# Chunked delta-rule recurrence on 8 cores: a turn-by-turn order rewritten as two interleaved streams with 64-column levels

## The chip, the cores and the metric

One Trainium2 chip, 8 cores, one program on all of them. The metric is the device time of the slowest core in microseconds. Each core has TensorE (PE), VectorE (DVE), ScalarE (ACT), GpSimd (POOL) and a queue for transfers (SP). The engines run their own instruction lists in order and wait for each other by semaphores.

## The reference

One step of a hybrid decoder trunk for a prompt of 2048 tokens and 8 samples of 8 tokens. What matters here is the time mixing of 12 heads of 64:

```python
def step(s, inp):
    r_t, w_t, k_t, v_t, kk_t, a_t = inp
    sa = jnp.einsum('bhvk,bhk->bhv', s, -kk_t)
    s = (s * w_t[:, :, None, :] + sa[..., None] * (kk_t * a_t)[:, :, None, :]
         + v_t[..., None] * k_t[:, :, None, :])
    return s, jnp.einsum('bhvk,bhk->bhv', s, r_t)
```

Around it stand a normalised projection (before) and the output projection with a gated feed-forward part (behind).

## The kernel before, in words

Three phases run one after the other. `phase_a` projects all tokens and stores the features. `phase_b` (lines 437 to 1379) is the recurrence, and the only phase that the change touches. `phase_c` does the output and feed-forward products for the core's own 256 tokens and its sample. Every core gets its tokens at the end of a window of 2048, so each runs the state over all chunks, and outputs only for the last two and the sample.

`phase_b` works in turns t = 0 to 17: 16 chunks of 128 tokens (t < NT), the sample with 8 (t = 16) and one closing turn. Chunks from NPRE = 14 are full (`full(t)`): they have outputs. In a turn stand, for chunk t: transposes of values and keys (L1116, L1120, L1126), products of decayed keys with keys, written through triangular masks by `copy_predicated` (L1146, L1154; L920 to L926), then the inverse of a 128x128 triangular matrix per head. The inverse is built in half precision by doubling: five levels (`levels`) of a product `ph` with `t16` (L1287), its masking on VectorE (L955), two products with `tt16` (L1299 and L1305, the second being the transpose), and copies of both by ScalarE and VectorE (L785, L789, L959). A sixth level joins the two blocks of 64 (L1285). Twelve heads go in three groups of four. The residual (L1312 to L1314), its copy (L974) and one more product (L1229, L983) refine the inverse to `tt`.

For chunk t-1 (q) the turn holds `inner` (L1317), `solve` (L1326), `states` (L1347) and, if it has outputs, `attend`, `gate` and `mixed`. For chunk t+1 it holds the head: `head_sums`, `head_rates`, `head_decays`, `spread_norms` on TensorE, `head_decay` and `head` on ScalarE, `key_squares`, `key_norms`, `keys` on GpSimd. All this shares the eight PSUM banks pA to pD. The order is written out by hand, each engine's list for itself, with waits on counts. `keep_clock` (L1087) issues matmuls on zeros, nine in a turn (L1204, L1231). Every turn ends with a drain of each engine, and the next starts with

```python
for e, s in turn.items():
    if e != me and t:
        eng.wait_ge(s, done(t - 1))
```

(L568; for SP and GpSimd). The tile m3 is cleared at L880, ahead of the constants' arrival.

Of the kernel before, what the change touches and what calls it, by code (L numbers as in the profile page):

```python
# [29 lines left out]
P = 128  # L30
# [406 lines left out]
def phase_b(nc, io, dr, spent):  # L437
    with ExitStack() as ctx:
# [8 lines left out]
        lvl, w1 = m.sb("lvl", [P, 5, P]), m.sb("w1", [P, P])  # L447
# [5 lines left out]
        hka, cka = m.sb("hka", [P, RB]), m.sb("cka", [P, RB])  # L453
# [4 lines left out]
        zeros = m.sb("zeros", [P, 512], F16)  # L458
# [6 lines left out]
        kn = m.sb("kn", [P, RB, P])  # L465
        sq = m.sb("sq", [P, RB, P])
# [33 lines left out]
        turn = {e: m.sem(f"turn_{e}") for e in ("pe", "act", "dve", "pool")}  # L500
        S = {x: m.sem(x) for x in (
# [9 lines left out]
        def bank16(g, n):  # L511
            return (pB, pB, pC)[g][0:n, g % 2].bitcast(F16)[:, 0:512].rearrange("p (h t) -> p h t", h=4)[:, :, 0:n]
# [23 lines left out]
        levels = lambda n: range(6) if n == P else range(2)  # L536
        joins = lambda l: l == 5
        NL = 6
        lix = lambda t, l, g: (t * NL + l) * 3 + g
        ACT_TTC, DVE_TTC = (0, 2), (1,)  # L540
        pair = lambda t, l, g: (pC, pA)[lix(t, l, g) % 2]
        top, low = slice(0, HB), slice(HB, P)

        def ttc_wait(eng, t, l, g):

            if g in ACT_TTC:
                eng.wait_ge(S["ttc"], done((t * NL + l) * len(ACT_TTC) + ACT_TTC.index(g)))
            else:
                eng.wait_ge(S["ttd"], done((t * NL + l) * len(DVE_TTC) + DVE_TTC.index(g)))

        def product(t, l, g, n):

            hs, p = slice(4 * g, 4 * g + 4), bank(pair(t, l, g), 0, P)
            return (p[low, :, top], t16[low, hs, top]) if joins(l) else (p[0:n, :, 0:n], t16[0:n, hs, 0:n])

        def transposed(t, l, g, n):
            hs, p = slice(4 * g, 4 * g + 4), bank(pair(t, l, g), 1, P)
            return (p[top, :, low], tt16[top, hs, low]) if joins(l) else (p[0:n, :, 0:n], tt16[0:n, hs, 0:n])
# [5 lines left out]


        early = lambda t: not full(t - 1)

        def begin(eng, me, t):  # L568

            for e, s in turn.items():  # L570
                if e != me and t:
                    eng.wait_ge(s, done(t - 1))

        def turns(body):
            for t in range(NT + 2):
                body(t, t % 2, size(t) if t <= NT else 0)

# [7 lines left out]
        def _(sp):  # L585
            sp.dma_start(fm[:, STATE[0]:19], dr["fm"][:, STATE[0]:19, 0:P]).then_inc(f_in, 16)
# [4 lines left out]
            for name, dst in CONSTS:  # L591
                sp.dma_start(dst[:], io[name]).then_inc(cons, 16)

            def body(t, u, n):
                begin(sp, "sp", t)
                if full(t) and t < NT:
                    sp.dma_start(uf[:, u], dr["fm"][:, NSH:NFM, t * P - HIST:t * P + P]).then_inc(u_in[fx(t)], 16)
                if t == NT:
                    sp.dma_start(ufs[:, :, HIST:], dr["fm"][:, NSH:NFM, SEQ:TT]).then_inc(u_in[2], 16)
                    sp.dma_start(ufs[:, :, 0:HIST], io["pool0"]).then_inc(u_in[2], 16)  # L600
                    sp.wait_ge(u_in[1], landed(0))
                    sp.dma_start(io["o_poolp"], uf[:, (NT - 1) % 2, :, P:P + HIST]).then_inc(keep_st, 16)
                    sp.wait_ge(u_in[2], landed(1))
                    sp.dma_start(io["o_pools"], ufs[:, :, TS:TS + HIST]).then_inc(keep_st, 16)
                if t < NT:

                    for r in ("vt", "a", "kq", "tw", "km"):
                        sp.wait_ge(S[r], done(t))
                    if full(t):
                        for r in ("re", "rkp", "tg"):  # L610
                            sp.wait_ge(S[r], done(fx(t)))
                    nn, f0, f1 = size(t + 1), 0 if full(t + 1) else STATE[0], NSH if full(t + 1) else 19
                    sp.dma_start(fm[:, f0:f1, 0:nn], dr["fm"][:, f0:f1, (t + 1) * P:(t + 1) * P + nn]).then_inc(f_in, 16)
                q = t - 1
                if q >= 0 and full(q):
# [4 lines left out]
                if t == NT:  # L620
                    sp.wait_ge(S["sn"], done(NT - 1))
# [4 lines left out]
            turns(body)  # L626
# [4 lines left out]
        def _(pool):  # L631
            pool.memset(mhalf[:], -0.5).then_inc(S["const_set"], 1)
            pool.memset(gneps[:], GN_EPS).then_inc(S["const_set"], 1)
            pool.wait_ge(S["const_set"], done(1))
            pool.wait_ge(first_in, landed(NFIRST - 1))

            def body(t, u, n):
                if t == 0:
                    key_squares(0)
                    key_norms(0)  # L640
                    keys(0)
                    pool.wait_ge(cons, landed(NCONST - 1))
                begin(pool, "pool", t)
                q, u2, n2 = t - 1, 1 - u, size(t - 1)
                outputs = q >= 0 and full(q)
                if outputs:
                    mix_windows(q, u2, n2)
                if n and full(t):
                    pool.wait_ge(S["km"], done(t))
                    pool.tensor_tensor(sq[:, :, 0:n], fm[:, 0:RB, 0:n], km[:, :, 0:n], ALU.mult).then_inc(S["rkp"], 1)  # L650
                if outputs:
                    pool.wait_ge(S["u"], done(q))
                    pool.wait_ge(S["bonc"], done(fx(q)))
                    pool.tensor_tensor(heads(xu[:, 0], n2), heads(vt[:, u2], n2),
                                       bon[0:n2, u2, :, None].broadcast_to([n2, H, HD]), ALU.mult).then_inc(S["bv"], 1)
                    pool.wait_ge(S["bv"], done(fx(q)))
                    pool.tensor_tensor(xu[0:n2, 0], xu[0:n2, 0], lnb[0:n2], ALU.add).then_inc(S["lb"], 1)
                    pool.wait_ge(S["var"], done(fx(q)))
                    pool.tensor_tensor(mv[0:n2, 2], mv[0:n2, 2], gneps[0:n2], ALU.add).then_inc(S["veps"], 1)
                    pool.wait_ge(S["veps"], done(fx(q)))  # L660
                    pool.tensor_tensor(mv[0:n2, 3], mv[0:n2, 2], mhalf[0:n2], ALU.pow).then_inc(S["rs"], 1)
                if n:
                    for g in range(2):
                        first_level(t, g, n)
                    for g in range(3):
                        low_part(t, g, n)
                if q >= 0:
                    carry_state(q, u2, n2)
                if outputs:
                    pool.wait_ge(S["onr"], done(fx(q)))  # L670
                    pool.tensor_tensor(on[0:n2], on[0:n2], lnw[0:n2], ALU.mult).then_inc(S["lw"], 1)
                    pool.wait_ge(S["lw"], done(fx(q)))
                    pool.wait_ge(S["lb"], done(fx(q)))
                    pool.tensor_tensor(on[0:n2], on[0:n2], xu[0:n2, 0], ALU.add).then_inc(S["onb"], 1)
                if t < NT:
                    key_squares(t + 1)
                    key_norms(t + 1)
                    keys(t + 1)
                pool.drain().then_inc(turn["pool"], 1)
# [1131 lines left out]
```

## Time and profile before

| | us |
|---|---|
| three runs, median (lowest, highest) | 1675.39 (1666.87, 1678.66) |
| profiled execution | 1665.24 |
| its span on the slowest core | 1663.4 |
| spans of the eight cores | 1652.5 to 1663.4 |
| busy: PE, DVE, ACT, POOL | 1415.1, 1026.9, 672.0, 404.4 |

All rows are of one profiled execution on its slowest core. A matmul in single precision shows as two records. Two instructions of one engine can overlap in the records, since the next starts before the last has drained; start to start is what one costs its engine. PEclk is the granted share of 2.4 GHz.

### The profile page before, as it was taken

What the parts mean: (1) busy time and instruction counts of PE and PEld (TensorE: products, weight loads), DVE (VectorE), ACT (ScalarE), POOL (GpSimd) and SP (SyncE); (2) the same over time, 40 slices, a digit from 0 to 9 for tenths busy, and PEclk for the clock granted to TensorE, in tenths of its full rate; (3) what the DMA queues carried; (4) which work ended last, traced back from release to release, by engine and by line L of the source; (5) the groups of instructions that cost most, each with busy time, mean ns of one, the idle gap of its engine ahead of it and who ended that gap; (6) DMA issues with size and microseconds to landing.
All of it is one profiled execution on the core that took longest, in us unless ns stands there. A gap on an engine that the chain in (4) does not pass through costs nothing. (4 is left out here: it accounts for less than half of the span.)

```text
span 1663.4 us, 31567 instructions; the slowest of 8 cores (1652.5 to 1663.4 us)
## 1 busy us (share of the span) xinstructions
PE 1415.1 (85%) x12863; PEld 1291.8 (78%) x12863; DVE 1026.9 (62%) x2021; ACT 672.0 (40%) x1267; POOL 404.4 (24%) x314
## 2 busy tenths in 40 slices
PE   6989999999468888888888888888968646899996
PEld 5989999999457777777777777776757426799996
DVE  5655555794367777776767777777653215667742
ACT  4110101233055556655555566653432103544441
POOL 2100000364133332333333323333432220100001
PEclk9989999999779999999999999999977557899998
DMA  5521222274400000000000000011001118446650
GB/s 166 179 76 48 86 67 71 78 187 130 114 22 22 22 22 22 20 4 22 22 22 22 22 22 13 11 33 36 7 1 28 31 40 289 127 154 180 203 187 27
DMA packets 87918, 117.89 MB, mean 71 GB/s; under 512 B 15392, under 2 KB 71200, under 8 KB 87648
## 3 DMA queue, kind: packets, MB, share of 16 engines
q1 hardware_dynamic: 87776, 115.88, 23.5%
q8 instruction: 104, 1.70, 0.4%
q14 instruction: 38, 0.31, 0.1%
HBM read 95.09 MB, written 20.77 MB: 70 GB/s over the span
## 5 line engine op out<-in xcount | busy, mean ns | idle before, releaser
L63 PE MATMUL a_pp<-a_xh,a_wh 128*128 128x384 f32 (+2 forms) x824 | 264.3, 321 | 16.8 <-DVE a_wl L182 12.6
L64 PE MATMUL a_pp<-a_xl,a_wh 128*128 128x384 f32 (+2 forms) x824 | 262.7, 319 | 0.0
L65 PE MATMUL a_pp<-a_xh,a_wl 128*128 128x384 f32 (+2 forms) x824 | 262.4, 318 | 0.0
L955 DVE TENSOR_TENSOR b_x<-b_pB,b_lvl 128x512 f16<-128x512 f32 (+1 forms) x246 | 157.6, 674 | 72.1 <-PE b_pB L1287 70.6
L63 PEld LDWEIGHTS a_pp<-a_xh,a_wh 128*128 128x128 f32 x824 | 159.6, 194 | 17.9 <-issue 12.6
L64 PEld LDWEIGHTS a_pp<-a_xl,a_wh 128*128 128x128 f32 x824 | 159.4, 193 | 0.0
L65 PEld LDWEIGHTS a_pp<-a_xh,a_wl 128*128 128x128 f32 x824 | 159.3, 193 | 0.0
L1549 DVE TENSOR_TENSOR c_wl<-c_wraw,c_wh 128x1024 fp32r<-128x1024 f32 (+1 forms) x76 | 99.5, 1309 | 62.3 <-ACT c_wh L1506 60.3
L1287 PE MATMUL b_pB<-b_t,b_ph 128*128 128x128 f16 (+1 forms) x984 | 92.3, 219 | 46.9 <-DVE b_x L955 25.5
L1506 ACT ACTIVATE c_wh<-c_wraw 128x1024 fp32r<-128x1024 f32 (+1 forms) x76 | 85.7, 1128 | 106.0 <-PE c_pb L65 34.8
L1287 PEld LDWEIGHTS b_pB<-b_t,b_ph 128*128 128x128 f16 (+1 forms) x984 | 59.4, 97 | 75.6 <-DVE b_x L955 39.1
L785 ACT ACTIVATE b_t<-b_pA 128x512 f16<-128x512 f32 (+1 forms) x147 | 80.8, 549 | 69.3 <-PE b_pA L1299 66.0
L785 ACT ACTIVATE b_t<-b_pC 128x512 f16<-128x512 f32 (+1 forms) x147 | 85.1, 579 | 55.9 <-PE b_pC L1299 55.9
L364 DVE SCALAR_TENSOR_TENSOR a_out<-a_dif,a_mu,a_raw 128x384 f32<-128x384 f32 (+2 forms) x85 | 72.0, 846 | 36.1 <-DMA s_fm<-a_out 28.0
L63 PE MATMUL c_pa<-c_o,c_wh 128*128 128x264 f32 x224 | 67.9, 303 | 29.2 <-DMA c_o<-s_o 17.8
L716 POOL TENSOR_TENSOR b_rn<-b_rn,b_mhalf 128x12 f32<-128x12 f32 (+1 forms) x17 | 38.5, 2267 | 192.0 <-DVE b_rn L994 192.0
L182 POOL TENSOR_TENSOR a_wl<-a_wraw,a_wh 128x1024 fp32r<-128x1024 f32 x29 | 72.2, 2509 | 50.6 <-ACT a_wh L178 50.5
L685 POOL TENSOR_TENSOR b_tt<-b_ph,b_w 128x512 f16<-128x512 f16 (+1 forms) x34 | 37.6, 1107 | 147.0 <-DVE b_ph L932 147.0
L249 POOL TENSOR_TENSOR a_rstd<-a_rstd,a_mhalf 128x3 f32<-128x3 f32 x6 | 6.0, 992 | 268.4 <-DVE a_rstd L321 268.4
L178 ACT ACTIVATE a_wh<-a_wraw 128x1024 fp32r<-128x1024 f32 x38 | 39.4, 1055 | 73.1 <-DMA a_wraw<-in_w_in 69.9
L1486 POOL TENSOR_TENSOR c_rstd<-c_rstd,c_mhalf 128x3 f32<-128x3 f32 x3 | 2.6, 856 | 271.2 <-DVE c_rstd L1566 271.2
L63 PEld LDWEIGHTS c_pa<-c_o,c_wh 128*128 128x128 f32 x224 | 44.5, 199 | 30.7 <-issue 29.7
(268 smaller groups left out, 3992.6 us busy)
## 6 DMA issues: line engine op xcount, KB each, us to landing
c_wraw<-in_w_ffn_in SPq DMA_DIRECT2D x44, 512.0 KB, 3.6
a_wraw<-in_w_in SPq DMA_DIRECT2D x38, 512.0 KB, 5.3
b_fm<-s_fm SPq DMA_DIRECT2D x14, 832.0 KB, 5.6
c_wraw<-in_w_ffn_out SPq DMA_DIRECT2D x16, 704.0 KB, 4.3
s_fm<-a_out SPq DMA_DIRECT2D x52, 192.0 KB, 1.9
a_xraw<-in_xT SPq DMA_DIRECT2D x16, 384.0 KB, 7.6
s_fm<-a_out SPq DMA_DIRECT2D x33, 128.0 KB, 1.9
c_wraw<-in_w_branch SPq DMA_DIRECT2D x8, 512.0 KB, 12.5
```

Of the source, the lines that this page charges most:

```text
L63: pe.matmul(out, lhs[0], rhs[0], start=first, stop=False)
L64: pe.matmul(out, lhs[0], rhs[1], start=False, stop=False)
L65: return pe.matmul(out, lhs[1], rhs[0], start=False, stop=last)
L178: act.activation(slot(i)[0], wraw[:, i % NWRAW], ACT.Copy).then_inc(wh_done, 1)
L182: eng.tensor_tensor(slot(i)[1], wraw[:, i % NWRAW], slot(i)[0].bitcast(F32), ALU.subtract).then_inc(sem, 1)
L364: dve.scalar_tensor_tensor(out[:, b, 0:w], dif[:, 0:w], mu[:, s:s + 1], raw[:, b, 1:1 + w], ALU.mult, ALU.add).then_inc(mixed_done, 1)
L716: pool.tensor_tensor(rn[0:n, 1], rn[0:n, 0], mhalf[0:n], ALU.pow).then_inc(S["rn"], 1)
L785: act.activation(dst, src, ACT.Copy).then_inc(S["tc"], 1)
L955: dve.tensor_tensor(x16[0:n, hs, 0:n], bank(pB, g % 2, n), lb, ALU.mult).then_inc(S["xm"], 1)
L1287: mm = pe.matmul(o[0:n, 0:n], ph[0:n, k, 0:n], t16[0:n, k, 0:n], start=True, stop=True)
L1506: act.activation(wh[:, i % NSPLIT, 0:width(i)], wraw[:, i % NRAW, 0:width(i)], ACT.Copy).then_inc(wh_done, 1)
L1549: dve.tensor_tensor(wl[:, i % NSPLIT, 0:width(i)], wraw[:, i % NRAW, 0:width(i)], wh[:, i % NSPLIT, 0:width(i)].bitcast(F32), ALU.subtract ...
```

## The change

`phase_b` is rewritten; its arithmetic stays, apart from scalings that move between factors. Barriers, `turn` and `keep_clock` are gone. A turn now consists of 15 slots (5 levels, 3 groups), each followed by `meanwhile`, and of `between`. Three things change in kind:
- Levels work on the two blocks of 64 tokens alone, with 64-column matmuls; the product and its transpose lie in one bank, and ScalarE copies both with one instruction (the last level with two). `tt` is one tile, not two.
- In `meanwhile` stand the whole head of t+1 (now in pA), `solve` and `states` of t-1, and for chunks without outputs half of `inner` of t itself.
- In `between` stand the join, the masks of t+1 (all in pA, where they used pA and pB), the rest of `inner`, residual and refinement, and the first inverse of t+1. The rounding of `lT` to `ph` and the copy to `tt` move from VectorE to ScalarE, the identity being added by a matmul.

TensorE, the core of the diff:

```diff
+            def second_products(t, l, g):
+                n = size(t)
+                pe.wait_ge(S["xm"], done(lix(t, l, g)))
+                if 3 * l + g >= 2:
+                    pe.wait_ge(S["tc"], done(lix(t, l, g) - 2))
+                o, w = second64(l, g), min(n, HB)
+                for h in range(4):
+                    for r in blocks(n):
+                        pe.matmul(o[r, 0, h, 0:w], inv64[r, g, 1, h, 0:w], x64[r, 4 * g + h, 0:w], start=True, stop=True)
+                        mm = pe.matmul(o[r, 1, h, 0:w], x64[r, 4 * g + h, 0:w], inv64[r, g, 1, h, 0:w], start=True, stop=True)
+                mm.then_inc(S["tp"], 1)
...
+            def meanwhile(t, l, g):
+                q, outputs, ahead = t - 1, t - 1 >= NPRE, t < NT
+                if ahead:
+                    if (l, g) == (0, 0):
+                        key_sums(t + 1)
+                    if (l, g) == (0, 1):
+                        decay_in(t + 1)
+                    if (l, g) == (1, 1):
+                        rates(t + 1)
+                    if (l, g) == (2, 1):
+                        decays(t + 1)
+                    if (l, g) == (3, 1):
+                        spread_norms(t + 1)
+                if q >= 0:
+                    if (l, g) == (0, 2):
+                        solve(q, range(0, 6))
+                    if (l, g) == (1, 0):
+                        solve(q, range(6, H))
+                if outputs:
+                    if (l, g) in ((1, 2), (2, 0), (2, 2)):
+                        a = 4 * ((1, 2), (2, 0), (2, 2)).index((l, g))
+                        attend(q, range(a, a + 4))
+                    if (l, g) == (3, 2):
+                        states(q, range(RB))
+                    if (l, g) == (4, 1) and ahead:
+                        values(t + 1)
+                    if (l, g) == (4, 2):
+                        gate(q)
+                else:
+                    if q >= 0 and (l, g) == (2, 0):
+                        states(q, range(0, 3))
+                    if q >= 0 and (l, g) == (2, 2):
+                        states(q, range(3, RB))
+                    if (l, g) == (3, 2):
+                        values(t + 1)
+                    if (l, g) == (4, 2):
+                        inner_waits(t)
+                        inner(t, range(0, 6))
+
+            def between(t):
...
+                if joins(t):
+                    first_product(t, JOIN, 2)
+                    join(t, 0)
+                if ahead:
+                    all_masked(t + 1)
+                    masked(t + 1, 0)
+                if joins(t):
+                    join(t, 1)
+                    join(t, 2)
+                if not outputs and t <= NT:
+                    inner(t, range(6, H))
+                if t <= NT:
+                    residual(t, 0)
+                    residual(t, 1)
+                if ahead:
+                    masked(t + 1, 1)
+                if t <= NT:
+                    refine(t, 0)
+                    residual(t, 2)
+                    refine(t, 1)
+                    refine(t, 2)
+                if ahead:
+                    first_inverse(t + 1, 0)
+                if outputs:
+                    mixed(q)
+                if ahead:
+                    masked(t + 1, 2)
+                if outputs and t <= NT:
+                    inner_waits(t)
+                    inner(t, range(0, H))
+                if ahead:
+                    kept_keys(t + 1)
+                    first_inverse(t + 1, 1)
+                    kept_rates(t + 1)
+                    first_inverse(t + 1, 2)
```

VectorE in the slots, and the clear of m3, now behind the head of chunk 0:

```diff
+                if ahead:
+                    if (l, g) == (0, 1):
+                        sums(t + 1)
+                    if (l, g) == (1, 0):
+                        log_decay(t + 1)
+                    if (l, g) == (1, 2):
+                        inverse_norms(t + 1)
+                    if (l, g) == (2, 1):
+                        rate_keys(t + 1)
+                    if (l, g) == (3, 2):
+                        unit_keys(t + 1)
+                    if (l, g) == (4, 0):
+                        rated(t + 1)
+                    if (l, g) == (4, 2):
+                        decayed(t + 1)
+                if q >= 0 and not outputs and (l, g) == (3, 0):
+                    take_state(q)
...
+                if t <= NT and (l, g) == ((4, 2) if outputs else (4, 1)):
+                    scale_state(t)
...
+            decayed(0)
+            dve.memset(inv[:], 0.0).then_inc(S["m3z"], 1)
+            dve.memset(m3[:], 0.0).then_inc(S["m3z"], 1)
```

ScalarE has `tanh_in` at (0, 0), `decay_in` at (0, 2), `take` of u at (1, 1), `rates` at (1, 2) and (2, 0), the two `decays` (exp) at (2, 2) and (3, 0), `values` at (4, 0). In `between` GpSimd takes `low_part` 0, `key_norms(t+1)`, `low_part` 1 and 2, then `carry_state`, `rated_keys`, `decayed_keys` and `key_squares(t+2)`.

## Rows read from the trace of the kernel before

**Rows 1.** The page's first line.
```profile
span 1663.4 us, 31567 instructions; the slowest of 8 cores (1652.5 to 1663.4 us)
```

**Rows 2.** Windows by stage: us, then busy of PE, PEld, DVE, ACT, POOL, PEclk, DMA share, GB/s.
```profile
432.40:480.40 48.00, 18.82 (x121) 15.77 (x122) 25.74 (x37) 13.30 (x30) 14.42 (x12) 0.64 0.40 102
480.40:1130.50 650.10, 567.29 (x6602) 487.09 (x6603) 474.32 (x872) 381.88 (x792) 219.71 (x150) 0.99 0.08 19
1130.50:1362.10 231.60, 171.90 (x1560) 138.18 (x1557) 106.65 (x270) 65.26 (x151) 75.65 (x86) 0.76 0.08 18
```

**Rows 3.** Timeline of ACT, line 767: start, duration, engine, instruction, idle before it.
```profile
655.42 0.81 ACT L767 ACTIVATE b_vt<-b_pC 128x768 f32<-128x768 f32 x1 [3.51 <-PE b_pC L1095]
702.41 0.81 ACT L767 ACTIVATE b_vt<-b_pC 128x768 f32<-128x768 f32 x1 [3.52 <-PE b_pC L1095]
751.03 0.81 ACT L767 ACTIVATE b_vt<-b_pC 128x768 f32<-128x768 f32 x1 [5.14 <-PE b_pC L1095]
1130.55 0.81 ACT L767 ACTIVATE b_vt<-b_pC 128x768 f32<-128x768 f32 x1 [3.50 <-PE b_pC L1095]
1188.46 0.81 ACT L767 ACTIVATE b_vt<-b_pC 128x768 f32<-128x768 f32 x1 [3.51 <-PE b_pC L1095]
```

**Rows 4.** Windows: one turn, and two stretches of 2 us in the turn from 702.4.
```profile
608.45:655.42 46.97, 40.94 (x483) 35.17 (x482) 34.62 (x66) 27.61 (x57) 16.00 (x11) 1.00 0.08 20
...
744.00:746.00 2.00, 0.76 (x7) 0.45 (x7) 2.00 (x5) 1.89 (x5) 1.38 (x1) 1.00 0.00 0
...
748.00:750.00 2.00, 2.00 (x12) 2.00 (x12) 1.97 (x3) 0.00 (x0) 0.00 (x0) 0.50 0.00 0
```

**Rows 5.** Timeline of PE: full-size matmuls, then 64x64 ones and the next full-size one.
```profile
677.02 0.39 PE L1299 MATMUL b_pC<-b_x,b_tt 128*128 128x128 f16 x4
677.24 0.39 PE L1305 MATMUL b_pC<-b_tt,b_x 128*128 128x128 f16 x4
...
689.63 0.21 PE L1299 MATMUL b_pC<-b_x,b_tt 64*64 64x64 f16 x1
689.65 0.21 PE L1305 MATMUL b_pC<-b_tt,b_x 64*64 64x64 f16 x1
...
689.89 0.60 PE L1090 MATMUL b_pD<-b_zeros,b_ident 128*128 128x512 f16 x2
```

**Rows 6.** Groups of one turn, shapes apart: count | busy us, mean ns | idle before.
```profile
L955 DVE TENSOR_TENSOR b_x<-b_pB,b_lvl 128x512 f16<-128x512 f32 x15 | 9.8, 686 | 2.6 <-PE b_pB L1287 2.5
...
L785 ACT ACTIVATE b_t<-b_pC 128x512 f16<-128x512 f32 x8 | 4.9, 613 | 1.3 <-PE b_pC L1299 1.3
...
L1322 PE MATMUL b_pD<-b_vt,b_m 128*128 128x64 f32 x24 | 3.3, 262 | 0.0
...
L1333 PE MATMUL b_pD<-b_xu,b_tt 128*128 128x64 f32 x24 | 2.9, 277 | 0.0
...
L1321 PE MATMUL b_pD<-b_sc,b_ar 128*128 128x128 f32 x12 | 2.6, 299 | 0.2 <-issue 0.2
...
L1354 PE MATMUL b_pD<-b_xu,b_bet 128*128 128x128 f32 x12 | 2.4, 279 | 0.0
...
L907 DVE TENSOR_TENSOR b_be<-b_be,b_em 128x768 f32<-128x768 f32 x2 | 1.9, 959 | 0.1
...
L925 DVE COPY_PREDICATED b_lT<-b_mask,b_pA 128x256 f32<-128x256 uint32 x4 | 1.8, 442 | 3.9 <-issue 3.3 <-PE b_pA L1154 0.5
...
L830 ACT ACTIVATE b_ic<-b_pD,b_hbicl 128x128 f32<-128x128 f32 x6 | 1.7, 375 | 0.8 <-PE b_pD L1264 0.8
...
L1264 PE MATMUL b_pD<-b_fm,b_wiclr 64*128 64x128 f32 x12 | 1.6, 280 | 0.0
```

**Rows 7.** Timeline of the opening, VectorE.
```profile
438.08 7.74 DVE L880 MEMSET b_m<- 128x9216 f32 x1 [1.98 <-issue]
```

**Rows 8.** Waits of PE in the tail (total, times, longest), and GpSimd's timeline there.
```profile
PE b_pB L1179 <- POOL b_tt L685: 16.7, 3, 9.1
...
1231.13 1.80 POOL L671 TENSOR_TENSOR b_on<-b_on,b_lnw 128x768 f32<-128x768 f32 x1
```

More of the change, by code:

```diff
@@ L563, in phase_b @@
         step0 = lambda t: H // 2 * min(t, NPRE) + H * max(t - NPRE, 0)
[L566 to L576, printed above, removed]
+        third = lambda t, g: range(steps(t) // 3 * g, steps(t) // 3 * (g + 1))
+        SLOTS = [(l, g) for l in range(5) for g in range(3)]
         FIRST = (("kk", kk), ("ka", ka), ("bicl", bicl), ("hsel", hsel), ("ident", ident), ("wdec", wdec), ("trip", trip))
@@ L631, in _ @@
         def _(pool):
[L632 to L679, printed above, removed]
@@ L849, in take, with decays @@
-            def take(q, n2, i, made, kept):
+                for b in bs:
+                    ins = act.activation(ic[:, b, 0:n], blk(pA, b, n), ACT.Tanh, scale=0.5, bias=hbicl[:, b:b + 1])
+                if bs[-1] == RB - 1:
+                    ins.then_inc(S["tha"], 1)
+            def decays(t, out, sign, sem):
+                n, u = size(t), t % 2
+                act.wait_ge(S["c"], done(t))
+                if sem == "ep":
+                    act.wait_ge(S["sn"], done(t - 3))
+                    last = pA[:, :, 0:3 * (P + 1)].rearrange("p c (b w) -> p c b w", b=3)[:, :, :, n]
+                    act.activation(dend[:, t % 3].rearrange("p (c b) -> p c b", c=2), last, ACT.Exp).then_inc(S["de"], 1)
+                for c in range(2):
+                    sums = pA[:, c, 0:3 * (P + 1)].rearrange("p (b w) -> p b w", b=3)[:, :, 0:n + 1]
+                    ins = act.activation(out[:, u, 3 * c:3 * c + 3, 0:n + 1], sums, ACT.Exp, scale=sign)
+                ins.then_inc(S[sem], 1)
@@ L850, in take @@
+            def take(q, i, made, kept):
+                n2 = size(q)
                 act.wait_ge(S[made], done(q))
@@ L871, in _ @@
+            decay_in(0)
+            rates(0, range(RB))
+            decays(0, ep, 1.0, "ep")
+            decays(0, em, -1.0, "em")
+            values(0)
+            kept_keys(0)
+            kept_rates(0)
+            for g in range(3):
+                rounded(0, g)
+            for t in range(NT + 2):
+                for l, g in SLOTS:
+                    if l < levels(t):
+                        level(t, l, g)
+                    meanwhile(t, l, g)
+                between(t)
         @block.vector
@@ new lines, in _ @@
+            pe.wait_ge(first_in, landed(NFIRST - 1))
+            pe.wait_ge(S["zeroed"], done(4))
+            pe.wait_ge(S["hb"], done(3))
+            key_sums(0)
+            decay_in(0)
+            rates(0)
+            decays(0)
+            spread_norms(0)
+            values(0)
+            kept_keys(0)
+            kept_rates(0)
+            pe.wait_ge(cons, landed(NCONST - 1))
+            all_masked(0)
+            for g in range(3):
+                masked(0, g)
+            for g in range(3):
+                first_inverse(0, g)
@@ new lines, in _ @@
+            for t in range(NT + 2):
+                if t <= NT:
+                    for g in range(2):
+                        first_product(t, 0, g)
+                for l, g in SLOTS:
+                    if l < levels(t):
+                        if g == 0:
+                            first_product(t, l, 2)
+                        second_products(t, l, g)
+                        if g and (l + 1 < levels(t) or joins(t)):
+                            first_product(t, l + 1, g - 1)
+                    meanwhile(t, l, g)
+                between(t)
```

1085 lines of the change are left out of this document (586 added, 499 removed), and 4 rows, old and new, of the table S.

## The prediction

> **What bounds the kernel now.** I read the page first, then the stretches by stage, then one turn of the recurrence engine by engine. The span is 1663.4 us [rows 1]. Its middle is phase B, which nothing overlaps: it starts at 432.4 and its last store is issued at 1362.1, 929.7 us, and the change is in it alone. Cut by stage, it has an opening of 48 us, a long even part of 650 us at a clock of 0.99, and a tail of 232 us with TensorE busy for three quarters at a clock of 0.76 [rows 2]. The even part is a repeated turn: the copy of the values at L767 starts at 655.42 and again at 702.41, so a turn is 47.0 us (10 of the 13 from 514 to 1130 are within 0.2 of that); the turn with the first full chunk, 1130.55 to 1188.46, takes 57.9 [rows 3].
>
> In that turn TensorE is busy for 40.9 of 47.0 us, VectorE 34.6, ScalarE 27.6, GpSimd 16.0 [rows 4]. "Busy" counts the 0.17 us in which a matmul drains; start to start I count 37 us of TensorE work, 2.2 of it the dummy matmuls of L1090. So 10 us of the turn are waits. They are spread over an order written by hand in which each engine waits for another: no engine is full. What the turn costs is the longest path through these waits.
>
> **The change, part by part (a turn of the even part).**
>
> *Levels.* 15 level groups per turn (5 levels, 3 groups of 4 heads). Each has 4 matmuls of L1287 and 8 of L1299 and L1305, 0.055 us apart: 0.67 us, 10.0 a turn. They become 24 matmuls of 64 columns in two blocks. The trace has the like at the joining level: eight 64x64 matmuls start between 689.63 and 689.76, two for two in other column halves of the array, 0.017 us each; the next full-size matmul starts at 689.89, so going back costs 0.1 [rows 5]. 24 x 0.017 = 0.41; should pairs in one half not overlap, 24 x 0.027 = 0.65. I take 0.43, 6.5 a turn: 3.5 less. VectorE's product with the mask (0.69 for 512 columns [rows 6]) has 256: 0.42 by the 0.27 that 256 elements less take in these rows; 4 us less, and its 5 copies of L959, of like size, go. ScalarE copies product and transpose at once, 15 (18 with the halves of the last level) x 0.5 in place of 25: 3.5 less.
>
> *Other work off TensorE.* The transposes of the first level become 10 small matmuls a group (0.3 for 0.23); the residual keeps 3 x 0.67; the last product gains an identity matmul (3 x 0.45 for 3 x 0.22); the nine dummy matmuls go (2.2). The states' products get 64 columns, 4 per block in place of 2 of 128: 2.6 now (L1354 and L1355), 1.3 if the halves overlap, I take 2.0. Sum: 37 - 3.5 - 2.2 + 0.9 - 0.6 = 31.6 us of TensorE work.
>
> *What moves.* Head of t+1, solve, states and half of the inner product come between the level groups; masks, joins and the refining are interleaved behind them. The barriers of a turn (a drain and four semaphores) go. I laid the new order down by hand from rows 5 and 6, each piece at its start-to-start time, 0.2 us from matmul to reader, 0.1 from the others.
> 1. 0 to 10.7: TensorE bound. 5 groups (2.2), sums of squares and decay product (1.3 + 1.4; rows of L1249 and L1264 are their like), solve 2.8 (L1333), rates 1.5, and 1.5 of waits for the first masks' products and for the sums, which hold VectorE's queue.
> 2. to 15.4: not TensorE. ScalarE has two level copies (0.5 apart, L785) and six tanh (1.7, L830), then VectorE forms km (0.9, as L907), and behind it in its queue stands the level product for which the next first product waits (0.5). TensorE has 2.1 of work in these 4.7.
> 3. to 20.7: decays 1.4, states 1.0, a group 0.45, then exp and exp (0.95, 0.85) with a level copy between (0.5).
> 4. to 28.7: spread 0.7 and then a chain on VectorE: unit keys 1.0, level, rated 0.9, level, state scaling 1.1 (twice 0.55), level, 1.2 for the three: 25.6. TensorE, with 1.3 of work in these 4, still needs the copy of a group (1.0), then runs half the inner product (2.0: L1321 and L1322 are 4.0 start to start, 2.6 and 3.3 with their drains).
> 5. to 43.4, between the levels: joins 0.6, masks 3 x 1.0, inner 2.0, residuals 2.0, refinings 1.35, first inverses 0.9, two transposes 1.3, together 11.2; and four waits: the remainder behind the masks' copies (0.7; the two copy pairs of L925 and L926 are 1.4), the copy of the refined third (0.85), the copy of the keys between the two transposes (1.05), the last first inverse on VectorE (0.9).
> Then some 11 changes between 64-wide and full matmuls at 0.1: 44.5 us for 47.0. With waits at their least (those of step 1 and 5 alone remain) it is 31.6 + 1.1 + 5 = 38; with TensorE's clock lost, below, 50 and more. I take 44.5, since the row for each piece is at hand.
>
> *A rule against it.* Matmuls on different quarters of the array start 0.016 us apart here [rows 5]. By the Trainium skill, "TensorE: Matmul & The Clock Gate", section "Wait — 56ns, not 53.3ns?", start to start never drops below about 25 ns however small the matmul; the rows go below that for this pair of tiles. By that rule 24 would be 0.6 us a group, and the turn an estimated 2.5 us longer.
>
> *Opening.* Masks' tile m3 is now cleared (7.7 us [rows 7]) behind the head of chunk 0 instead of while the constants load, and decays wait for the rates, since both use pA. The head of chunk 0 ends at 467.5; + 1.3 + 7.7 for the two clears; three thirds of masks at 2.4, less the first product; 2 for the first inverse: 485, against 480.6 now. Opening 52.6.
>
> *Tail.* Two turns hold full masks: 6 pairs that share one tile in place of 3, each 1.0 on TensorE and then 1.4 on VectorE: 7.2 more, with bonus sums and the second query product 9 more: 53.5 each. The turn with the first outputs: values kept at 10.5, attend 7.7 and levels 2.0, norm 2.4, states 2.4, state and its variance 4.5, GpSimd's power 2.6, scale, affine (2 x 1.8 [rows 8]) and gate 5.5, transposes 1.3, copies 3.0, inner and the last transposes 8.2: 50; TensorE is at half clock in part of it as now (waits of up to 9.1 us for GpSimd [rows 8]), + 5: 55. The sample's turn, the same chain without levels, 45; the last turn 36, as now.
> Sum: 52.6 + 41 (turn 0, no solve) + 12 x 44.5 + 2 x 53.5 + 55 + 45 + 36 = 870.6 for 929.7: 59 us less. Of these 27 come from the turns of the even part and 32 from the tail.
>
> The profiled execution took 1665.24 us with its 1663.4 of span; 1665.2 - 59 = 1606. The median of the three runs is 1675.4, 10 above, so I give 1616.
>
> **The rivals.**
> *Slower: the clock.* After the change no dummy matmul keeps TensorE at work. Now its one thin place is 744 to 746, busy 0.76 of 2.0, and there the clock fell to 0.50, until about 750 [rows 4]; such a turn is 48.6 (702.41 to 751.03 [rows 3]) for 47.0. The new order has thin places in steps 2 and 4 and at the end of 5 (work of 1.3 in 4, 4 in 7). If it falls at all three, some 14 us of work run at half clock, half of the loss hidden: +7, T = 51.5, 12 x 7 = 84 more, 1616 + 84 = 1700. It decides from 4.9 us a turn on (59 / 12). For: thinner places than now. Against: before each stands dense work, and 10 of 13 turns pass now. The Trainium skill ("TensorE: Matmul & The Clock Gate", "HAM oscillation") says that such pauses throttle a loop each time round; the trace agrees for the turn above and not for the ten that pass.
> *No gain: new waits.* The interleaved order is in-order on each engine, and a piece that is late holds the levels behind it. If each of the 15 slots waits 0.25 us more than laid down, T = 48 and the time 1658.
> *Small matmuls.* If each takes the 25 ns, or blocks are drained between, 0.16 more a group and the tail alike: T = 46.5, 1640.
> *More gain.* If waits 2 to 4 are covered, since VectorE and ScalarE have 10 and more us free: T = 39, 12 x 5.5 = 66 less, 1550.
>
> **How the numbers follow.** Chances: forecast (T 43 to 46.5) 0.43, more gain 0.15, small matmuls 0.10, no gain 0.16, clock 0.16. A measurement of this kernel tells about 1% (17 us) from no change. Faster by over 1% (below 1658.6): 0.43 + 0.15 + 0.08 + 0.05 = 0.71; within 1%: 0.02 + 0.11 = 0.13; slower 0.16. The range 1550 to 1680 leaves out the lower half of "more gain" and most of "clock".
>
> **What would show it.** Right: a turn of 43 to 46 us, L767's successor that far apart; a level group of under 0.5 us on TensorE; clock of the even part over 0.95; a gap before the next first product of level 3 behind km, and one while the state is scaled. Wrong: a clock below 0.9 in the even part, or a turn under 41, which would say that the waits of steps 2 to 4 are hidden.

## The result, and the profile after

The kernel after takes 1846.7 us, the median of four executions; the kernel before takes 1675.7 beside it. Both kernels have executions in a slower state, in which the cores of one die show a lower granted clock, and from here on times and ratios are medians over the others alone: 1834.7 for the kernel after, a ratio of 1.096 with a 95% interval of 1.089 to 1.103. The forecast was 1616, its range ended at 1680. The profiled execution took 1835.69 us with a span of 1833.8. The page's first lines, and of its picture in 40 slices the lines of PE and of its clock:

```profile
span 1833.8 us, 38770 instructions; the slowest of 8 cores (1801.9 to 1833.8 us)
...
PE 1531.5 (84%) x16505; PEld 1403.9 (77%) x16505; DVE 864.2 (47%) x1888; ACT 607.1 (33%) x1099; POOL 375.4 (20%) x297
...
PE   6899999995588888878887878887778764889997
...
PEclk9999999997557767688878776677876555989998
```

PE is "busy" for most of nearly every slice, and this is what misleads: a matmul at half clock is busy for longer (the eight of L1368 show 0.42 us at 1024.13, where the clock is 0.50, and 0.31 at 1015.53, where it is 1.00). The line below tells it. From slice 10 to slice 34, all of phase B, the granted clock is between 0.5 and 0.8. By stage (windows, columns as in [rows 2]: us, then PE, PEld, DVE, ACT, POOL busy, PEclk, DMA share, GB/s), the opening, the even part (turns 1 to 12) and all behind it:

```profile
432.60:485.00 52.40, 21.31 (x96) 17.37 (x96) 18.75 (x22) 9.54 (x22) 16.45 (x12) 0.50 0.35 97
...
551.60:1238.30 686.70, 575.94 (x8472) 505.94 (x8472) 292.03 (x672) 284.08 (x564) 171.93 (x120) 0.75 0.07 17
1238.30:1536.60 298.30, 222.78 (x2673) 181.98 (x2673) 103.87 (x282) 77.86 (x171) 78.57 (x88) 0.67 0.05 14
```

The even part had 0.99 [rows 2]. The turns, by the copy of the values (L816, the successor of L767), timeline of ScalarE:

```profile
703.62 0.81 ACT L816 ACTIVATE b_vt<-b_pD 128x768 f32<-128x768 f32 x1
765.16 0.81 ACT L816 ACTIVATE b_vt<-b_pD 128x768 f32<-128x768 f32 x1
819.88 0.81 ACT L816 ACTIVATE b_vt<-b_pD 128x768 f32<-128x768 f32 x1
...
983.89 0.81 ACT L816 ACTIVATE b_vt<-b_pD 128x768 f32<-128x768 f32 x1
1036.28 0.81 ACT L816 ACTIVATE b_vt<-b_pD 128x768 f32<-128x768 f32 x1
```

One order of instructions, and turns of 61.5, 54.7 and 52.4 us. Windows over just these turns set the clock beside them:

```profile
703.62:765.16 61.54, 52.89 (x706) 46.74 (x706) 24.44 (x57) 23.78 (x47) 14.34 (x10) 0.67 0.06 17
...
819.88:874.58 54.70, 44.93 (x706) 39.23 (x706) 24.24 (x57) 23.57 (x47) 14.34 (x10) 0.81 0.07 18
...
983.89:1036.28 52.39, 42.90 (x706) 37.32 (x706) 24.33 (x57) 23.59 (x47) 14.44 (x10) 0.84 0.06 17
```

VectorE, ScalarE and GpSimd have the same work in all three (24.4, 23.7, 14.4 us; VectorE had 34.6 [rows 4]): only TensorE's clock differs. Drawn on from the first two, 6.84 us for 0.14 of clock would make some 45.4 at a clock of 1.00; this is an estimate, against the forecast of 44.5. How the clock is lost shows inside the turn from 983.9, in stretches of 2 us:

```profile
981.89:983.89 2.00, 0.58 (x24) 0.50 (x24) 2.00 (x3) 1.19 (x3) 1.05 (x1) 1.00 0.42 88
983.89:985.89 2.00, 0.60 (x23) 0.52 (x25) 1.95 (x5) 1.93 (x3) 0.00 (x0) 1.00 1.12 317
985.89:987.89 2.00, 2.00 (x31) 1.94 (x28) 1.97 (x4) 1.18 (x2) 0.91 (x1) 0.54 0.12 29
...
1021.89:1023.89 2.00, 0.57 (x24) 0.39 (x18) 1.20 (x2) 1.25 (x4) 0.00 (x0) 0.92 0.01 4
1023.89:1025.89 2.00, 1.76 (x14) 1.73 (x15) 0.52 (x2) 0.00 (x0) 0.00 (x0) 0.50 0.03 8
```

TensorE is busy for 1.2 of 4 us (VectorE has `rated`, level products and the state's scaling then), and behind it the clock is at its lower level, 1.2 of 2.4 GHz. The same comes after the wait for km. The waits of TensorE in the twelve even turns (total, times, longest):

```profile
PE b_pC L1380 <- DVE b_x L1052: 30.7, 24, 1.5
PE b_pB L1368 <- DVE b_x L1052: 26.0, 41, 1.7
PE b_pB L1365 <- DVE b_x L1052: 13.6, 12, 1.1
```

With five smaller rows (9.5, 9.3, 7.7, 6.7 and 6.4) they come to 110 us, 9.2 a turn, none over 1.7. In eleven turns of the kernel before (514.4 to 1036.4) TensorE is idle for 66.4 us by the same reading, 6.0 a turn, and its largest rows are:

```profile
PE b_pB L1287 <- DVE b_x L955: 17.9, 22, 1.1
PE b_pC L1229 <- DVE b_tt L983: 14.9, 11, 1.4
```

(The 10 us of the prediction are another reading: a turn less the work counted from start to start.) So the idle time grew by half, and its places changed. The two thinnest stretches of 2 us in before's turn from 608.45 stand below; the clock is at 1.00 through both, and ten of its thirteen turns run at 1.00 throughout:

```profile
624.95:626.95 2.00, 0.79 (x13) 0.47 (x10) 1.95 (x5) 1.39 (x3) 0.70 (x1) 1.00 0.00 0
649.45:651.45 2.00, 0.65 (x13) 0.50 (x11) 2.00 (x5) 1.97 (x6) 1.82 (x1) 1.00 0.00 0
```

The turn of after from 983.9 has five such places, and three of them are thinner or longer: 981.89 to 985.89 and 1021.89 above, and 0.44 of 2 us busy from 1035.39.

Where the time went, by the forecast's own terms. A turn starts here where VectorE's third first inverse ends (551.6 for turn 1, 1238.3 for turn 13); phase B starts at 433.6 with its first load and ends with VectorE's last rounding, at 1536.6.

| part | forecast | after | over |
|---|---|---|---|
| opening | 52.6 | 58.8 | 6.2 |
| turn 0 | 41 | 59.2 | 18.2 |
| turns 1 to 12 | 534 (44.5 each) | 686.7 (57.2) | 152.7 |
| turns 13, 14 | 107 | 137.0 | 30.0 |
| turn 15 | 55 | 76.5 | 21.5 |
| turns 16, 17 | 81 | 84.8 | 3.8 |
| phase B | 870.6 | 1103.0 | 232.4 |

### The profile page after: what moved, and what is told of

The parts are those of the page before. It is cut to its first block and busy times, and to the rows that moved or that the text cites. A ratio compares the mean times of both kernels' runs of the same rounds, so it can differ in the third digit from the quotient of the medians.

```text
span 1833.8 us, 38770 instructions; the slowest of 8 cores (1801.9 to 1833.8 us)
## 1 busy us (share of the span) xinstructions
PE 1531.5 (84%) x16505; PEld 1403.9 (77%) x16505; DVE 864.2 (47%) x1888; ACT 607.1 (33%) x1099; POOL 375.4 (20%) x297
## 5 line engine op out<-in xcount | busy, mean ns | idle before, releaser
L865 ACT ACTIVATE b_inv<-b_pC 128x512 f16<-128x512 f32 (+1 forms) x195 | 115.5, 592 | 292.3 <-PE b_pC L1381 291.7
L1052 DVE TENSOR_TENSOR b_x<-b_pB,b_lvl 128x256 f16<-128x256 f32 (+1 forms) x246 | 98.3, 414 | 106.4 <-PE b_pB L1368 105.4
L1380 PE MATMUL b_pC<-b_x,b_inv 64*64 64x64 f16 (+1 forms) x1944 | 113.1, 211 | 37.1 <-DVE b_x L1052 37.1
L1380 PEld LDWEIGHTS b_pC<-b_x,b_inv 64*64 64x64 f16 (+1 forms) x1944 | 88.0, 122 | 68.8 <-DVE b_x L1052 40.3
L1368 PE MATMUL b_pB<-b_inv,b_ph 64*64 64x64 f16 (+1 forms) x1944 | 81.5, 211 | 60.7 <-DVE b_x L1052 37.2
L1368 PEld LDWEIGHTS b_pB<-b_inv,b_ph 64*64 64x64 f16 (+1 forms) x1944 | 59.3, 122 | 76.4 <-ACT b_inv L865 42.8
L1381 PE MATMUL b_pC<-b_inv,b_x 64*64 64x64 f16 (+1 forms) x1944 | 110.1, 208 | 0.0
L1442 PEld LDWEIGHTS b_pD<-b_vt,b_m 128*128 128x128 f32 (+1 forms) x408 | 93.7, 315 | 2.5 <-issue 2.5
L1442 PE MATMUL b_pD<-b_vt,b_m 128*128 128x64 f32 (+1 forms) x408 | 93.9, 385 | 0.0
L1381 PEld LDWEIGHTS b_pC<-b_inv,b_x 64*64 64x64 f16 (+1 forms) x1944 | 89.6, 124 | 0.0
L1441 PE MATMUL b_pD<-b_sc,b_ar 128*128 128x128 f32 (+1 forms) x204 | 74.5, 468 | 5.5 <-DVE b_oT L1126 5.5
```

The costliest lines, as they stand in the source:

```text
L865: act.activation(inv64[0:n, g, :, :, 0:min(n, HB)], second64(l, g)[0:n, :, :, 0:min(n, HB)], ACT.Copy).then_inc(S["tc"], 1)
L1052: dve.tensor_tensor(x64[0:n, four(g), 0:w], first64(g)[0:n, :, 0:w], lb, ALU.mult).then_inc(S["xm"], 1)
L1368: mm = pe.matmul(o[r, h, 0:w], ph[r, u, k, r], inv64[r, g, 0, h, 0:w], start=True, stop=True)
L1380: pe.matmul(o[r, 0, h, 0:w], inv64[r, g, 1, h, 0:w], x64[r, 4 * g + h, 0:w], start=True, stop=True)
L1381: mm = pe.matmul(o[r, 1, h, 0:w], x64[r, 4 * g + h, 0:w], inv64[r, g, 1, h, 0:w], start=True, stop=True)
L1442: mm = pe.matmul(pdh(pD, h, n), m3[0:n, u, h, 1, 0:n], vt[0:n, u, hc(h)], start=False, stop=h % 2 == 1)
```

## The experiments

The theory was that TensorE's clock makes the loss and that the new order at full clock is about as fast as laid down; the rival, that the order's own waits cost it and that the low clock only goes with them. A dummy matmul has 128 columns of float16 (`ident16` times `ident16`), written where nobody reads, 0.055 us at full clock. Ratios are to the kernel before, run beside each; turn is the mean of turns 1 to 12 of the profiled execution (in before and e3_before_bare, of 11 turns from L767 to L767), clock is over them. The medians of the kernel before differ between the rounds of runs, so compare kernels of different rounds by their turns as well.

| kernel | us | ratio [95%] | turn | clock |
|---|---|---|---|---|
| before | 1667 to 1678 | 1 | 47.5 | 0.99 |
| after | 1834.7 | 1.096 [1.089, 1.103] | 57.2 | 0.75 |
| e1_fill | 1705.6 | 1.023 [1.016, 1.030] | 47.2 | 0.96 |
| e2_dense | 1923.1 | 1.151 [1.144, 1.158] | 61.4 | 0.83 |
| e3_before_bare | 1681.7 | 1.008 [1.005, 1.011] | 48.1 | 0.94 |
| e4_open | 1826.7 | 1.094 [1.088, 1.100] | 57.8 | 0.74 |
| e5_all | 1686.0 | 1.008 [1.004, 1.011] | 47.5 | 0.96 |
| e6_levels | 1765.0 | 1.057 [1.050, 1.064] | 51.7 | 0.85 |
| e7_half | 1702.2 | 1.018 [1.010, 1.027] | 46.6 | 0.97 |
| e8_sums_half | 1733.0 | 1.033 [1.025, 1.040] | 49.4 | 0.92 |
| e9_sums_full | 1689.9 | 1.007 [1.004, 1.010] | 46.3 | 0.99 |
| e10_short | 1687.5 | 1.013 [1.008, 1.018] | 46.4 | 0.99 |
| e11_twice | 1822.9 | 1.091 [1.087, 1.096] | 57.2 | 0.84 |

**e1_fill.** Dummies ahead of twelve waits:

```diff
+                    if 3 * l + g >= 2:
+                        pe.wait_ge(S["tc"], done(lix(t, l, g) - 2))
+                        fill(("s", l, g), pC[:, (3 * l + g) % 2])
                     pe.wait_ge(S["xm"], done(lix(t, l, g)))
...
+FILL = {"first": 10, "p02": 6, ("s",0,2): 4, ("p",2,2): 7, "p30": 22, ("s",3,1): 12, ("p",4,2): 3, ("s",4,1): 18, "p50": 14, "refine": 7, "inverse": 10, "kept": 8}
```

> The kernel after, with 121 dummy matmuls of 128 columns a turn (0.055 us each at full clock, 6.7 us) put ahead of the twelve waits at which TensorE stands idle, in parts of PSUM that nobody reads there. Theory (the clock is the cause; the layout by hand held): even-part clock above 0.95 (0.73 after), a turn of 45 to 48 us (57.2 after), kernel about 1846.7 - 12 x 10.5 = 1720 us. Rival (the new waits cost what was lost, and the low clock only rides on them): the clock rises, but the turn stays above 53 and the kernel above 1800.

The theory held: 0.96 and 47.2 us, with 6.7 us more of work in a turn. Two turns of it (windows, from L816's successor to the next):

```profile
616.18:661.72 45.54, 43.33 (x827) 38.04 (x827) 24.70 (x58) 23.59 (x48) 14.43 (x10) 1.00 0.08 20
661.72:708.86 47.14, 45.03 (x827) 38.87 (x827) 24.31 (x57) 23.59 (x47) 14.37 (x10) 0.96 0.08 21
```

At clock 1.00 the turn is 45.5; one short fall to half clock makes it 47.1. The rival's turn of over 53 came in none of the twelve; the longest took 52.4, at a clock of 0.84.

**e2_dense.** As many dummies, in the densest stretch:

```diff
                 pe.wait_ge(S["ttf"], done(3 * q + 2))
+                for _ in range(60):
+                    pe.matmul(pD[:, 1, 384:512], ident16[:], ident16[:], start=True, stop=True)
                 for k in hs:
```

> The kernel after, with as many dummy matmuls (120 a turn), but put into the densest stretch, ahead of the two halves of the solve, so that the thin places stay as they are. Theory (the thin places lower the clock): the clock stays under 0.8, the turn gets 7 to 13 us longer than after's 57.2, kernel 1930 to 2000. Rival (TensorE's mean work per turn is what counts): clock above 0.95 and a turn near 51.

The time went the theory's way, but less far than expected: 1923 us for at least 1930, a turn 4 us over after's for 7 to 13, and the clock at 0.83 where it was to stay under 0.8.

```profile
549.50:1285.73 736.23, 619.92 (x9912) 552.04 (x9912) 292.62 (x672) 283.29 (x564) 171.71 (x120) 0.83 0.06 16
```

Twice the share of the clock that is missing, times the turn, is the time at half clock: 29 us a turn in after, 21 here. So the dense dummies do give something back: 6.6 us of work lengthened the turn by 4.1. Dummies in the waits (e1_fill) brought the time at half clock down to 4 us. Their number is the same; their place decides whether they pay.

**e3_before_bare.** Kernel before, `keep_clock` empty.

```diff
-                for _ in range(n):
-                    pe.matmul(p[:, 0], ident16[:], zeros[:], start=True, stop=True)
+                pass
```

> The kernel before without its nine dummy matmuls of 512 columns a turn. If they are what keeps its clock at 0.99: clock of the even part under 0.85, turn 50 to 57, kernel 1720 to 1800. If the order alone holds the clock: a turn of 45 to 47 and 1650 to 1675.

Both expectations missed: the clock fell to 0.94, a turn went from 47.5 to 48.1, the time rose by 0.8%. So the dummies of before are worth more than they cost, but the old order holds most of its clock without them:

```profile
513.15:1042.34 529.19, 459.60 (x5194) 410.49 (x5193) 375.67 (x705) 302.85 (x628) 176.72 (x121) 0.94 0.07 19
```

That the change drops them is thus a small part of the loss; its new thin places are the large one.

**e4_open.** `inv` and `m3` cleared ahead of the wait for the constants.

```diff
+            dve.memset(inv[:], 0.0).then_inc(S["m3z"], 1)
+            dve.memset(m3[:], 0.0).then_inc(S["m3z"], 1)
             dve.wait_ge(first_in, landed(NFIRST - 1))
```

> The kernel after, with the clears of inv and m3 (1.3 and 7.7 us) put ahead of the wait for the first constants. If the clear stood on the path of the opening: the first masks' copies start 8 to 9 us earlier than 481.5, kernel about 1838. If the opening waits for something else, no change.

From the sums to the first masks' copy it was 451.09 to 481.46 in after, 30.4 us; now 443.73 to 464.37, 20.6. VectorE's timeline of after:

```profile
473.68 7.74 DVE L1208 MEMSET b_m<- 128x9216 f32 x1 [1.87 <-issue]
481.46 0.43 DVE L1029 COPY_PREDICATED b_lT<-b_mask,b_pA 128x256 f32<-128x256 uint32 x1
```

Both clears stood on the path, the 7.7 us of m3 and the 1.3 of inv: 9.8 us go there, a little more than expected. The intervals of the two ratios (after and e4_open) overlap, so they do not resolve the gain of the whole. All kernels below have this edit.

**e5_all.** e1_fill's counts raised at five sites (139 a turn), and dummies in the tail:

```diff
+                    if full(t) and (g or h0):
+                        fill("masks", pB[:, 0] if g == 2 else pC[:, 0])
                     pe.wait_ge(S["am"], done(step0(t) + h0 - 1))
```

> e1_fill and e4_open together, with a few more dummies at the turn's own sites (142 a turn) and dummies in the tail too: between the pairs of the full masks, ahead of the transposes of the output, and over the whole of the last two turns, where PE has nothing else. Theory (the clock is the tail's loss too): tail's clock from 0.68 to over 0.85, tail from 272 us in e1_fill to 235 to 250; with 10 for the opening and up to 1.6 a turn for the last fall of the even part: 1709.7 - 10 - 30 - 10 = 1660, range 1640 to 1690. Rival (the tail is bound by the chains of VectorE, ScalarE and GpSimd): the tail's clock rises and the tail stays over 262; kernel 1685 to 1700.

The time, 1686.0, lies in the theory's range of 1640 to 1690 and in the rival's of 1685 to 1700 as well, so the tail decides. From the copy of chunk 14's values to the end it is 242 us (1129.65 to 1371.5), 273 in e1_fill: the theory's side. Turn 13 to the end:

```profile
1102.10:1371.54 269.44, 244.16 (x3460) 195.56 (x3457) 104.19 (x283) 78.18 (x171) 78.61 (x88) 0.87 0.07 16
```

In e1_fill the same stretch has 300.5 us at 0.70. The even part did not gain from the extra dummies (47.5 for 47.2).

**e6_levels.** Only the six sites between the levels are filled, none at the end of a turn.

```diff
-FILL = {"first": 10, "p02": 6, ("s",0,2): 4, ("p",2,2): 7, ..., "refine": 7, "inverse": 10, "kept": 8}
+FILL = {("p",2,2): 7, "p30": 22, ("s",3,1): 12, ("p",4,2): 3, ("s",4,1): 18, "p50": 14}
```

> e4_open with dummies (76 a turn) at the six sites between the levels alone, none at the end of the turn (first, p02, refine, inverse, kept). If each thin place lowers the clock by itself, the fall behind the end of the turn stays and the others go: clock of the even part near 0.87, turn 49 to 53, kernel 1740 to 1790. If the falls hang together (one place filled leaves time to recover): clock above 0.93 and a turn under 48. If these sites were not what starts a fall: clock under 0.78 and a turn over 55.

The first case's numbers came, as a mean: a turn of 51.7, clock 0.85, 1765 us. Of the 10.6 us between e4_open's turn and e1_fill's, 6.1 go with the sites between the levels and 4.5 more with those at the turn's end. The single turns are not alike, though: seven of the twelve took 54.7 to 55.0 at 0.78, three 46.9 at 0.96 and two 48.2 at 0.93. So it is not shown that each thin place lowers the clock by itself; in some turns, as in the second case, filling these six was nearly enough.

**e7_half.** Every count of e1_fill halved (`v // 2`), 59 dummies a turn.

> e4_open with half as many dummies as e1_fill at every site (60 a turn, 3.3 us). If it takes the thin places filled nearly to the end: clock 0.80 to 0.88, turn 50 to 55, kernel 1740 to 1800. If any activity in them is enough: clock above 0.93, turn 45 to 47.5, 1700.

Here the theory as I had sharpened it was wrong and the second case came: half the filling keeps the clock as well (0.97, turn 46.6, 1702 us). But for one turn of 51.5, turns of 45.4 and 46.9 alternate. It is the best look at the order itself, since these dummies delay least; its turn from 678.7 to 724.1 ran at full clock (timelines of TensorE and of VectorE; L1266 is the rates, L1388 a level's first product, L1402 a second product, L1276 the decays):

```profile
688.61 1.60 PE L1266 MATMUL b_pA<-b_fm,b_wiclr 64*128 64x128 f32 x12
...
694.65 0.31 PE L1388 MATMUL b_pB<-b_inv,b_ph 64*64 64x64 f16 x8 [0.86 <-DVE b_x L1055]
694.89 1.61 PE L1276 MATMUL b_pA<-b_trip,b_ld 128*128 128x129 f32 x12
...
699.57 0.20 PE L1402 MATMUL b_pC<-b_inv,b_x 64*64 64x64 f16 x2
...
708.88 0.21 PE L1385 MATMUL b_pB<-b_inv,b_ph 64*64 64x64 f16 x1
```
```profile
702.27 2.03 DVE L1005 SCALAR_TENSOR_TENSOR b_be<-b_ic,b_kn 128x768 f32<-128x768 f32 x1
...
723.45 0.69 DVE L1040 TENSOR_TENSOR b_inv<-b_pB,b_w 128x512 f16<-128x512 f32 x1 [0.88 <-PE b_pB L1356]
```

**e8_sums_half and e9_sums_full.** e7_half and e1_fill with e5_all's opening and tail, and ten dummies in the sums of squares:

```diff
                     mm = pe.matmul(pA[0:n, 0, 384 + 2 * b:386 + 2 * b], sq[:, b, 0:n], hsel[:], start=True, stop=True)
+                    if b < RB - 1:
+                        fill("sums", pA[:, 1])
```

> e7_half's counts at the turn's sites with e5_all's opening and tail, and ten more dummies a turn inside the sums of squares (twelve matmuls of 2 columns, 1.50 us, behind which the last fall of the turn sat in e1_fill, e5_all and e7_half), likewise in the bonus sums. Theory (that fall is the sums' own): every turn of the even part at clock 1.00 and 45.3 to 45.8 us, kernel 1685.99 - 13 x 1.6 - a few = 1655 to 1670, level with before. Rival (the fall comes from the sum of small waits over the last 24 us, wherever): a fall stays in each second turn, turns 45.3 and 46.9 in alternation, kernel 1675 to 1685.

> The same with e1_fill's counts at the turn's sites. If the dummies at the waits cost nothing: the same time as e8_sums_half within 5 us. If they delay the work behind them: 1 to 3 us a turn more than e8_sums_half where both are at clock 1.00.

Both cases laid down for e8_sums_half missed: it took 1733 us, not 1655 to 1670 and not 1675 to 1685. And the two kernels do not agree. With full counts ten of thirteen turns (L816 to L816) ran at 1.00 and took 45.93 to 45.96, where e1_fill had three such turns:

```profile
661.91:707.85 45.94, 43.82 (x837) 38.53 (x837) 24.60 (x57) 23.57 (x48) 14.41 (x10) 1.00 0.09 22
```

With half counts a pattern of three came, 53.6, 47.4 and 45.8, worse than e7_half, whose even turns lack only the ten dummies in the sums and three more at the waits (62 for 59). Where both are at 1.00 the 59 further dummies cost 0.15 us a turn (45.94 against 45.79): dummies in a wait are all but free. That the remaining fall is the sums' own is not shown: equal turns in a row still get different clocks, and a turn's own work doesn't tell which.

**e10_short.** Three dummies behind each block's product in the rates and decays of the chunk of 8 tokens.

```diff
+                    if n < P and b < RB - 1:
+                        fill("short", pA[:, 1, 384:512])
```

> e9_sums_full with 30 more dummies, once, in the head of the chunk of 8 tokens (its rates: twelve matmuls of 8 columns, 1.53 us, behind which the clock fell to 0.50 in e9_sums_full and stayed there for most of 28 us; and its decays). Theory (stretches of matmuls on 2 or 8 columns lower the clock like idle ones): turn 15 from 79.4 to 65 to 72 us, its clock over 0.9, kernel 8 to 12 us under e9_sums_full, level with before (ratio 0.995 to 1.003 where e9 had 1.007). Rival (the output products that follow, 1231 to 1250, lower it): the clock still falls there, no change beyond 3 us.

The rival's signs came: the kernel takes 1687.5 us for e9_sums_full's 1689.9 (the ratio is higher only because the kernel before was faster beside it, 1667 for 1678), the clock falls at the same place, and turn 15 is 84 us, 5 longer:

```profile
1228.00:1232.00 4.00, 4.00 (x56) 3.46 (x55) 1.47 (x4) 1.75 (x3) 2.56 (x2) 1.00 0.00 0
1232.00:1236.00 4.00, 4.00 (x45) 3.73 (x42) 0.43 (x1) 1.08 (x4) 0.72 (x1) 0.63 0.02 4
1236.00:1240.00 4.00, 4.00 (x43) 3.74 (x43) 0.00 (x0) 0.16 (x1) 0.00 (x0) 0.50 0.00 0
```

TensorE shows no gap there, though its "busy" also counts the time in which each short matmul drains. That the output products lower the clock is not shown by this: only that filling the short ones does not keep it. What lowers it in the output stage stays open.

**e11_twice.** Every level matmul issued twice ahead of its signal.

```diff
-                for h in range(4):
+                for h in list(range(4)) * 2:
```

> e4_open with every matmul of the levels issued twice into the same place ahead of its signal: 24 more 64-column matmuls a group, 15 groups, 0.4 us each, 6 us of work a turn at full clock. This gives the levels back the work on TensorE that the 64-column form took, and a bit more, while the waits stay where they are. If the thinner levels lowered the clock: clock of the even part over 0.9 and a turn of 49 to 53 (45.4 + 6, less what waits hide), kernel 1740 to 1780. If the waits alone do: clock at or under 0.78, turn 60 and over, kernel 1870 to 1930.

Neither case came; the result lies between the two: clock 0.84, a turn of 57.2, against 57.8 and 0.74 in e4_open.

```profile
541.71:1227.74 686.03, 596.21 (x12936) 531.91 (x12936) 289.87 (x672) 285.61 (x564) 171.70 (x120) 0.84 0.07 18
```

6 us more work a turn came free of charge. The waits did not quite stay where they were: TensorE is idle for 7.5 us a turn, where e4_open has 9.2. So the saving on the levels was no gain while the clock was low, and levels with more work hold more of the clock; but they alone do not hold it.

None of these kernels beats before. Of those with the new order, e5_all and e9_sums_full are nearest, 0.7 to 0.8% over it.

## Why the prediction was wrong

**The step that failed** is the choice between two cases, both worked out ahead. The forecast let the new order run at full clock (0.43), and the rival "the clock", which came, had 0.16 and a price of 84 us. The text named the thin places rightly (steps 2 and 4 and the end of 5), and then argued from "10 of 13 turns pass now" that dense work ahead of each protects it. That was evidence about an order with two thin places of 2 us in a turn, busy for 0.79 and 0.65 (the text speaks of one); the new order has places of 4 us with 1.2 of work, several in a turn, and the clock fell in every turn: none of the twelve was above 0.87. e1_fill and e2_dense show it from both sides: the same dummies take 10 us off a turn in the waits and add 4 to it in dense work. With the waits filled, the turn at clock 1.00 is 45.4 to 45.9, so the new order's own waits are not what cost the 12 us.

**Its price was mis-sized too.** It said that 14 us of work run at half clock and that half is hidden, 7 us a turn. At a mean clock of 0.75, half of 57.2 us ran at half clock, room for 14.3 us of full-clock work: that was about right. Hidden was little of it: 57.2 is 11.8 over the 45.4 of e7_half's undisturbed turns. And it was charged to 12 turns only, while turn 0 (a clock of 0.53 over 467.7 to 525.0), the masks' turns and the tail lost clock as well. A rule of the Trainium skill ("TensorE: Matmul & The Clock Gate", "HAM oscillation") was cited beside the rival and set aside for the ten turns that pass. The page's case is a loop with one long wait for a transfer in each round, behind which the clock is low each time; here the waits are short, none over 1.7 us, and the trace after the change agrees with the page in that the clock falls in every turn. e1_fill gives the price: 120 us over twelve turns.

**The layout by hand held, at full clock, to 0.9 us in the sum.** The forecast's steps against e7_half's turn, in us from the turn's start:

| end of step | forecast | e7_half |
|---|---|---|
| 1, rates done | 10.7 | 11.5 |
| 2, product behind km | 15.4 | 15.9 |
| 3, exp taken | 20.7 | 20.8 |
| 4, with half the inner product | 28.7 | 30.1 |
| 5, and mode changes | 44.5 | 45.4 |

Step 4 slipped most, by 1.3: `rated` was priced at 0.9 and took 2.03 (L1005 above). In the opening, alone, it is 0.96. In after's turn it starts at 981.82 while GpSimd's product of the keys runs from 981.22 to 982.94, and ends at 983.76, 0.8 behind that. The Trainium skill ("SBUF — State Buffer", "SBUF: two separate sides") says that VectorE with two inputs in SBUF and GpSimd hold a port pair in turn, each for its whole instruction; the rows fit that, and I had not laid GpSimd's row beside VectorE's.

**Small matmuls.** A level group is 0.41 us, 0.43 was forecast (timeline of TensorE in after; each row is a pair of halves):

```profile
1015.53 0.31 PE L1368 MATMUL b_pB<-b_inv,b_ph 64*64 64x64 f16 x8
1015.68 0.20 PE L1380 MATMUL b_pC<-b_x,b_inv 64*64 64x64 f16 x2
1015.71 0.20 PE L1381 MATMUL b_pC<-b_inv,b_x 64*64 64x64 f16 x2
...
1015.90 0.20 PE L1381 MATMUL b_pC<-b_inv,b_x 64*64 64x64 f16 x2
1016.02 0.32 PE L1462 MATMUL b_pD<-b_xu,b_tt 128*128 128x64 f32 x1
```

Sixteen in 0.25 us, 0.016 each: for this pair of tiles the rival of 25 ns falls, the measurement decides, and going back to full size costs 0.1 as laid down. (That rival's own sum was also off: 15 groups at 0.16 more are 2.4 us, a turn of 46.9 and 1645 us where it has 46.5 and 1640.)

**More gain** (T of 39) is refuted: the waits of steps 2 and 4 are not covered even at a clock of 1.00, where e7_half's turn still has 0.86 behind km (the row at 694.65) and takes 45.4.

**Opening, turn 0, tail.** The clear was seen on the path. The 6.2 over are mostly three things: the head of chunk 0 took 1.5 more (it ends at 470.2 for 467.5, of a phase that started 1.2 later), VectorE stood idle for 1.9 ahead of the clear (the row at 473.68), and the masks' thirds came 3.7 us apart, at half clock, for 2.4. Turn 0 was put at 41 and took 50.0 to 57.2 even where the later turns were near full clock. It starts at the low level (0.75 over its 54.0 us in e9_sums_full); what else holds it is not shown. Turns 13 and 14 were put at 53.5 and take 59.6 and 62.9 in e9_sums_full: their pairs of masks come 2.69 us apart where 1.0 + 1.4 was laid down, which is 1.7 for six pairs and leaves most of the 6.1 and 9.4 over unexplained. Turn 15 was put at 55; no run had it under 75.9. Its chain was priced from single rows, and as its clock never came up, how much of the 21 us is clock is not known.

**What the change is worth at full clock.** Turns of 45.4 to 45.9, dummies included, for 47.0 save some 1.1 to 1.6 a turn, 13 to 19 us over twelve, where 27 to 30 were forecast; the tail gives that back: from the copy of chunk 14's values to the end it is 242 us in e5_all and 253 in e9_sums_full, with TensorE at 0.86 and 0.83, for before's 231.6 at 0.76 [rows 2]. So no clear gain was shown even with most of the clock back.

## What to carry to other kernels

When a change takes work off TensorE, list in the new order every stretch in which it will wait, and compare each with the thinnest stretch that held the clock before: that short ones mostly pass says nothing of longer or more frequent ones. "Busy" is no proof, since half clock makes the engine look full; windows of one turn with the clock beside equal work on the other engines show it at once. Dummy matmuls belong into the waits, in PSUM that nobody reads then: there 59 a turn brought it from 57.8 to 46.6 us and 59 more cost 0.15, while 120 in dense work made a turn 4 us longer.

## What the hardware showed that was not expected

- Waits of at most 1.7 us, 9.2 in a turn of 57.2, went with a mean clock of 0.75; the kernel before holds 0.99 with waits of up to 1.4, 6.0 in a turn of 47.5.
- Identical turns in one run got different clocks, in patterns of two (45.3, 46.9) and of three (45.8, 47.4, 53.6), and adding 13 dummies to a turn changed the one into the other for the worse (e7_half, e8_sums_half).
- The clock fell in the output stage although TensorE shows 4.00 of 4 us busy, drains included, on both sides of the fall (e10_short, 1228 to 1236).
